# First RMSNorm of a hybrid decoder layer turned and scaled by one product, low-rank products begun on half the tokens, and expert ranks counted by a product

**Profile.** How to read it: one execution, slowest core, us unless ns; L and a number is a source line. 1 busy time by engine, 2 the same in 40 slices (tenths; PEclk the granted TensorE clock), 3 DMA queues, 4 the chain that set the end, 5 groups by cost and what they waited for, 6 DMA issues and landing times. The chain is left out here.

```text
span 2773.1 us, 37781 instructions
## 1 busy us (share of the span) xinstructions
PE 2648.1 (95%) x16257; PEld 1443.4 (52%) x16257; DVE 1019.4 (37%) x1643; ACT 546.5 (20%) x891; POOL 54.5 (2%) x63
## 2 busy tenths in 40 slices
PE   7999999999999999999999999999999599999996
PEld 4546556455546455465544497654445344444342
DVE  3443353635253453533126602436533511111113
ACT  3221221212131212211004215431100000000001
POOL 0000000000000000000000000000000000000002
PEclk9999999999999999999999999999999699999998
DMA  4111212120121212122253262235253689999997
GB/s 130 43 39 35 56 30 77 25 79 15 47 56 47 58 33 67 28 59 65 62 190 106 77 227 89 94 99 169 80 181 114 245 335 425 426 427 389 428 427 299
DMA packets 237123, 407.59 MB, mean 147 GB/s; under 512 B 65441, under 2 KB 188699, under 8 KB 224667
## 3 DMA queue, kind: packets, MB, share of 16 engines
q1 hardware_dynamic: 208848, 334.75, 33.8%
q10 hardware_dynamic: 22491, 49.94, 4.8%
q0 software_dynamic: 5616, 20.45, 1.9%
HBM read 330.02 MB, written 68.78 MB: 144 GB/s over the span
## 5 line engine op out<-in xcount | busy, mean ns | idle before, releaser
L568 PE MATMUL rwkv_pp<-mix_hT,rwkv_side_w 128*128 128x512 f32 x1024 | 482.1, 607 | 5.3 <-ACT rwkv_side_z L916 1.9
L534 PE MATMUL rwkv_pp<-mix_hT,rwkv_wt 128*128 128x512 f32 x768 | 334.9, 594 | 8.1 <-DVE rwkv_y_out L1161 4.1
L568 PEld LDWEIGHTS rwkv_pp<-mix_hT,rwkv_side_w 128*128 128x128 f32 x1024 | 183.7, 190 | 197.3 <-issue 183.0
L2607 PE MATMUL own_pp<-moe_ring,own_xT 128*128 128x512 f32 (+1 forms) x608 | 242.3, 598 | 2.6 <-DVE own_xT L2744 2.6
L534 PEld LDWEIGHTS rwkv_pp<-mix_hT,rwkv_wt 128*128 128x128 f32 x768 | 144.1, 190 | 192.9 <-issue 192.5
L916 ACT ACTIVATE rwkv_side_z<-rwkv_pp 128x512 f32<-128x512 f32 x80 | 47.8, 597 | 581.5 <-PE rwkv_pp L568 462.8
L2607 PEld LDWEIGHTS own_pp<-moe_ring,own_xT 128*128 128x128 f32 (+1 forms) x608 | 94.5, 172 | 112.7 <-issue 109.0
L1420 PE MATMUL qkv_pp<-mix_hT,qkv_w 128*128 128x512 f32 x352 | 152.4, 592 | 0.0
L565 PE MATMUL rwkv_pp<-rwkv_side_w,mix_hT 128*128 128x128 f32 x1024 | 127.8, 280 | 1.6 <-ACT rwkv_side_z L916 1.6
L2630 PE MATMUL own_pp<-moe_ring,own_hidT 128*64 128x512 f32 (+1 forms) x384 | 127.1, 594 | 0.8 <-DVE own_hidT L2755 0.8
L565 PEld LDWEIGHTS rwkv_pp<-rwkv_side_w,mix_hT 128*128 128x128 f32 x1024 | 118.8, 192 | 8.4 <-issue 3.6
(11 more groups left out here) (379 smaller groups left out, 3418.2 us busy)
## 6 DMA issues: line engine op xcount, KB each, us to landing
moe_ring<-moe_w SPq DMA_DIRECT2D x54, 2048.0 KB, 25.9
mix_yAB<-moe_w SPq DMA_DIRECT2D x18, 2048.0 KB, 25.6
mix_hT<-moe_w SPq DMA_DIRECT2D x16, 2048.0 KB, 26.6
rwkv_side_w<-w_in SPq DMA_DIRECT2D x42, 512.0 KB, 4.4
s_z_channel<-rwkv_side_z ACTq DMA_DIRECT2D x64, 256.0 KB, 3.5
rwkv_wt<-w_in SPq DMA_DIRECT2D x24, 512.0 KB, 6.3
s_y<-qkv_vb SPq DMA_DIRECT2D x24, 512.0 KB, 7.7
moe_ring<-moe_w ACTq DMA_DIRECT2D x6, 2048.0 KB, 8.7
```

Source lines behind the costliest of these rows:

```text
L534: mm = pe.matmul(pp[:, bank, :], w[:, kt, :], hT[:, kt, h * HALF:(h + 1) * HALF], start=kt == 0, stop=kt == KT - 1)
L568: mm = pe.matmul(pp[:, side_bank(n), :], side_w[s % 2][:, part, :], hT[:, part, h * HALF:(h + 1) * HALF], start=part == 0, stop=part == KT ...
L2607: mm = pe.matmul(pp[at, bank, :], xT[n % 2][:, kt, at], weights(w, n, h)[0][:, kt, :], start=kt == 0, stop=kt == KT - 1)
```

**Old kernel.**

- time, median of 3 runs: 2780.41 us (2775.2 to 2780.56)
- time of the profiled execution: 2774.91 us
- its span: 2773.1 us
- TensorE (PE) busy: 2648.1 us, 95%
- VectorE (DVE) busy: 1019.4 us, 37%
- ScalarE (ACT) busy: 546.5 us, 20%
- mean granted TensorE clock: 0.982

**Task.**

```python
def rms_norm(x, g):
    y = x * lax.rsqrt(jnp.mean(x * x, axis=-1, keepdims=True) + RMS_EPS)
    return y * g

h = rms_norm(x, norm_mix[l])
proj = h @ w_in[l]                       # holds the low-rank columns: 64 decay, 64 icl, 128 gate
za = token_shift_lerp(za, mu_a[l])       # z + (prev - z) * mu
r, k, v, w_lo, a_lo, g_lo = jnp.split(za, A_SPLITS, axis=-1)
...                                      # RWKV-7, dilated attention, gMLP, merge, w_out
def hierarchical_moe(h, rg, rgb, re, reb, w1, w3, w2):
    gsel = jnp.argmax(glog, axis=-1)     # one group of 8 experts
    top_v, top_i = lax.top_k(elog_g, 2)  # two experts in it
    wts = jax.nn.softmax(top_v, axis=-1) * p_g[:, None]
    ...                                  # each token through its two experts of 32
    hid = jax.nn.silu(xblk @ w1[e]) * (xblk @ w3[e])
    return hid @ w2[e]
```

**Patch.**

- The norm: the tile of x is multiplied as it is by a diagonal matrix of the reciprocal roots, which turns and scales it in one product; VectorE makes the 128x128 diagonal and no longer scales the tile. The rows of small parameters come as one array by one load, put first. ScalarE's square root runs once on a constant ahead of the first tile, and the first two tiles' roots follow their own squares.
- Low-rank products: the products over the first 512 tokens run in the norm block, in parts behind the turns of tiles 5, 6 and 7; those over the last 512 at the head of the RWKV block. The steps behind them go by halves.
- Routing: TensorE also sums the counts as a column; VectorE compares row and column, and a product with ones counts the rank. One step of the slots is fused. The expert of each rank is written down the partitions. Exponents and slots are made before the token list is waited for.
- The overflow list is made on VectorE in the expert block, after the first tile is scaled; the engines wait for it ahead of the extra units.

```diff
...
@@ -147,6 +149,7 @@
     c["slot_back"] = np.tile((np.arange(P) - SLOTS)[None], (P, 1))
     e = np.arange(N_EXPERTS)
     c["rank_key"] = np.tile((np.maximum(STATIC - e, 0) * 4 * T * N_EXPERTS - e)[None], (P, 1))
+    c["rank_col"] = c["rank_key"][0][p % N_EXPERTS][:, None]
     c["expert_ids"] = np.tile(np.arange(N_EXPERTS)[None], (P, 1))
     c["extra_ids"] = np.tile(np.arange(MAX_EXTRA)[None], (P, 1))
     c["token_ids"] = p[:, None] + P * np.arange(NT)[None]
@@ -203,13 +206,14 @@
     return w[:, ds(col, n)].rearrange("(k p) n -> p k n", p=P)
 
 
-def norm_block(nc, k, x, table_rows, ident_d, hT, table, ident, xt, xn, junk, stat, rows, pp, next_loads, next_clears):
+def norm_block(nc, k, x, table_rows, ident_d, hT, table, ident, xt, diag, junk, stat, warm, rows, pp, next_loads, next_clears, next_products):
 
     x_in = [k.sem(f"x_in{t}") for t in range(NT)]
     rows_in = k.sem("rows_in")
     ident_in = k.sem("ident_in")
     table_t = k.sem("table_t")
     table_ok = k.sem("table_ok")
+    warm_in, warm_out = k.sem("warm_in"), k.sem("warm_out")
     squares, roots = k.sem("squares"), k.sem("roots")
     mean, rstd, scaled, moved = (k.sem(f"norm_{n}") for n in ("mean", "rstd", "scaled", "hT"))
     turned = k.sem("norm_turned")
@@ -231,9 +235,10 @@
 
         @block.scalar
         def _(act):
+            act.dma_start(rows, table_rows).then_inc(rows_in, 16)
             act.dma_start(ident[:, :], ident_d).then_inc(ident_in, 16)
-            for row, src in table_rows:
-                act.dma_start(rows[row:row + src.shape[0], :], src).then_inc(rows_in, 16)
+            act.wait_ge(warm_in, 1)
+            act.activation(warm[:, 1:2], warm[:, 0:1], ACT.Sqrt).then_inc(warm_out, 1)
 
             def square(t):
                 act.wait_ge(x_in[t], 16)
@@ -241,12 +246,18 @@
                     act.wait_ge(squares, t)
                 act.activation(junk, xt[t], ACT.Square, accum_out=stat[:, t, 0:1]).then_inc(squares, 1)
 
-            square(0)
-            for t in range(NT):
+            def root(t):
+                act.wait_ge(mean, t + 1)
+                act.activation(stat[:, t, 2:3], stat[:, t, 1:2], ACT.Sqrt).then_inc(roots, 1)
+
+            for t in range(2):
+                square(t)
+                root(t)
+            square(2)
+            for t in range(2, NT):
                 if t + 1 < NT:
                     square(t + 1)
-                act.wait_ge(mean, t + 1)
-                act.activation(stat[:, t, 2:3], stat[:, t, 1:2], ACT.Sqrt).then_inc(roots, 1)
+                root(t)
 
         @block.vector
         def _(dve):
@@ -264,8 +275,11 @@
                 dve.wait_ge(rstd, t + 1)
                 if t >= 2:
                     dve.wait_ge(turned, t - 1)
-                dve.tensor_scalar(xn[t % 2], xt[t], stat[:, t, 2:3], None, ALU.mult).then_inc(scaled, 1)
-
+                if t == 0:
+                    dve.wait_ge(ident_in, 16)
+                dve.tensor_scalar(diag[t % 2], ident[:, :], stat[:, t, 2:3], None, ALU.mult).then_inc(scaled, 1)
+
+            dve.memset(warm[:, 0:1], 1.0).then_inc(warm_in, 1)
             scale(0)
             dve.wait_ge(table_t, 1)
             dve.tensor_copy(table[:, :], prow).then_inc(table_ok, 1)
@@ -278,15 +292,21 @@
         @block.tensor
         def _(pe):
             pe.wait_ge(ident_in, 16)
-            pe.wait_ge(rows_in, 16 * len(table_rows))
+            pe.wait_ge(rows_in, 16)
             pe.transpose(prow, rows, ident[0:N_ROWS, 0:N_ROWS]).then_inc(table_t, 1)
             for t in range(NT):
                 pe.wait_ge(scaled, t + 1)
                 if t >= 2:
                     pe.wait_ge(moved, t - 1)
                 for kt in range(KT):
-                    mm = pe.transpose(bank2(2 * (t % 2))[:, kt * P:(kt + 1) * P], xn[t % 2][:, kt * P:(kt + 1) * P], ident[:, :])
+                    mm = pe.matmul(bank2(2 * (t % 2))[:, kt * P:(kt + 1) * P], xt[t][:, kt * P:(kt + 1) * P], diag[t % 2],
+                                   start=True, stop=True)
                 mm.then_inc(turned, 1)
+                if t * P > HALF:
+                    if t == HALF // P + 1:
+                        pe.wait_ge(moved, HALF // P)
+                        pe.wait_ge(table_ok, 1)
+                    next_products(pe, t - HALF // P - 1)
 
 
 def phase_rwkv(nc, x, table_rows, w_in, w_decay2, a2, g2, cd, hT, table, ident, ya_d, z_channel, z_token, blocks_g, blocks_t, blocks_n, w0, w0_in):
@@ -460,16 +480,30 @@
         def first_clears(pool):
             pool.memset(lw[:, :, :], 0.0).then_inc(cleared, 1)
 
+        def lora_down(pe, j, h, kts):
+            for kt in kts:
+                mm = pe.matmul(pp[:, LORA_BANK[h][j], :], side_w[j][:, kt, :], hT[:, kt, h * HALF:(h + 1) * HALF],
+                               start=kt == 0, stop=kt == KT - 1)
+            if KT - 1 in kts:
+                mm.then_inc(lora_mm, 1)
+
+        def first_products(pe, part):
+            if part == 0:
+                pe.wait_ge(lora_w_in, 32)
+            lora_down(pe, 0, 0, range(3 * part, min(3 * part + 3, KT)))
+            if part == 2:
+                lora_down(pe, 1, 0, range(KT))
+
         flat = TT[:, :, :, :].rearrange("p m a n -> p (m a n)")
         xt = [flat[:, t * D:(t + 1) * D] for t in range(NT - 1)]
         spare = G[:, :, :, :].rearrange("p m a n -> p (m a n)")
-        norm_block(nc, k, x, table_rows, cd["ident"], hT, table, ident, xt + [spare[:, 0:D]], [spare[:, D:2 * D], Y[:, :]], y_out[:, :], gb[:, 0:NT, 0:3],
-                   prod[0:N_ROWS, 0:P], pp, first_loads, first_clears)
+        norm_block(nc, k, x, table_rows, cd["ident"], hT, table, ident, xt + [spare[:, 0:D]], [Y[:, u * P:(u + 1) * P] for u in range(2)], y_out[:, :],
+                   gb[:, 0:NT, 0:3], gb[:, NT, 0:2], prod[0:N_ROWS, 0:P], pp, first_loads, first_clears, first_products)
         block = ctx.enter_context(nc.Block())
 
         @block.sync
         def _(sp):
-            sp.wait_ge(lora_mm, 2)
+            sp.wait_ge(lora_mm, 4)
             side_weights(sp, 0)
             side_weights(sp, 1)
             loaded = 2
@@ -538,11 +572,8 @@
             def across(bank, lhsT, rhs, h):
                 return pe.matmul(pp[:, bank, :], lhsT, half(rhs, h), start=True, stop=True)
 
-            pe.wait_ge(lora_w_in, 32)
             for j in range(2):
-                for h in range(2):
-                    mm = project(2 * j + h, side_w[j][:, :, :], h)
-                mm.then_inc(lora_mm, 1)
+                lora_down(pe, j, 1, range(KT))
             pe.wait_ge(const_in, 7 * 16)
 
             def eighths():
...
@@ -847,10 +878,11 @@
         @block.scalar
         def _(act):
             act.wait_ge(lora_dve, 1)
-            for j in range(2):
-                act.wait_ge(lora_mm, j + 1)
-                act.activation(lo[:, j, :], bank2(2 * j), ACT.Copy, scale=lom[:, j:j + 1]).then_inc(lora_act, 1)
-            act.wait_ge(lora_dve, 3)
+            for h in range(2):
+                for j in range(2):
+                    act.wait_ge(lora_mm, 2 * h + j + 1)
+                    act.activation(half(lo[:, j, :], h), pp[:, LORA_BANK[h][j], :], ACT.Copy, scale=lom[:, j:j + 1]).then_inc(lora_act, 1)
+            act.wait_ge(lora_dve, 5)
             act.activation(lo[0:64, 0, :], lo[0:64, 0, :], ACT.Tanh).then_inc(lora_act, 1)
             act.activation(lo[:, 1, :], lo[:, 1, :], ACT.Sigmoid).then_inc(lora_act, 1)
             act.wait_ge(omp_set, 1)
@@ -1028,10 +1060,13 @@
             dve.tensor_scalar(lom[:, :], table[:, mu + 24:mu + 26], -1.0, 1.0, ALU.mult, ALU.add).then_inc(lora_dve, 1)
             dve.tensor_scalar(omp[:, :], table[:, first:first + 8 * N_PAIR], -1.0, 1.0, ALU.mult, ALU.add).then_inc(omp_set, 1)
             for j in range(2):
-                dve.wait_ge(lora_act, j + 1)
-                dve.scalar_tensor_tensor(out=lo[:, j, 1:T], in0=bank2(2 * j)[:, 0:T - 1],
-                                         scalar=table[:, mu + 24 + j:mu + 25 + j], in1=lo[:, j, 1:T],
-                                         op0=ALU.mult, op1=ALU.add).then_inc(lora_dve, 1)
+                dve.wait_ge(lora_act, j + 3)
+                for h in range(2):
+                    n = HALF - h
+                    toks = slice(h * HALF + 1, h * HALF + 1 + n)
+                    dve.scalar_tensor_tensor(out=lo[:, j, toks], in0=pp[:, LORA_BANK[h][j], 0:n],
+                                             scalar=table[:, mu + 24 + j:mu + 25 + j], in1=lo[:, j, toks],
+                                             op0=ALU.mult, op1=ALU.add).then_inc(lora_dve, 1)
             dve.wait_ge(const_in, 7 * 16)
             dve.wait_ge(omp_set, 1)
 
...
@@ -2186,6 +2220,8 @@
         tables = len(ROUTE_TABLES)
         pos = pp[:, 7, 0:NT * N_EXPERTS].rearrange("p (t e) -> p t e", t=NT)
         tot = pp[:, 0, 0:N_EXPERTS]
+        tot_col = pp[0:N_EXPERTS, 2, 0:N_EXPERTS]
+        rank_pp = pp[:, 3, 0:N_EXPERTS]
         table_pp = pp[:, 1, 0:NB + 1]
 
         def bank2(b):
```

(94 more changed lines are left out.)

**Predicted.** The prediction took the kernel as bound by TensorE (95% busy). About 5 us from the first norm and 5.5 us from routing summed to 10.5 us, 2780.4 to 2770 us, range 2763 to 2777.

**Effect.** About level: a run takes 0.46% less time than it did.

The changed kernel takes 2764.19 us (median of 4, 2762.72 to 2767.43) against 2780.3 us for the kernel before on the same chip; the ratio is 0.9954, with a 95% interval of 0.994 to 0.9967. It is faster, by about 12.8 us by the ratio (0.0046 x 2780.3; the interval reaches from 9.2 to 16.7 us). The two medians by themselves lie 16.1 us apart, but each is the middle of only four executions.

The account below looks back on a forecast made before the run.

Parts of the forecast that it names:

- the right two places: TensorE's waits at the first norm and at the end of routing, the only places said able to give time.
- The first stage: First norm with the low-rank products: these end near 54.5 us instead of 59.5, 5 us gained.
- the first turn at 6 us: First norm: one load of the rows and an early root table put tile 0's turn near 6 us.
- The ranks: End of routing: ranks by product save about 1 us, the fused step 0.45, added column totals cost about 1.5.
- which gather bounds the end of routing: End of routing: the gather issued at 2187.86 us bounds, landing near 2193; about 5.5 us gained.
- the sum: Whole kernel: the gains at the first norm and in routing together give 10.5 us.
- The other side: Norm's products at half rate throughout, low-rank products ending near 67 us, gather late under weight loads: 2786 us; slower 0.05.

**Why the prediction was right, and which of its steps missed.**

The change makes the kernel faster by 0.46% (2780.3 to 2764.19 us, ratio 0.9954, interval 0.994 to 0.9967), about 12.8 us by the ratio, where 10.5 us were forecast. The main cause is shown, stage by stage: two places where TensorE had waited became shorter. The first norm with the low-rank products ends 4.6 us sooner (the k projection starts at 54.77 us instead of 59.34), and from the last choice of experts to the experts' first turn 4.8 us less pass (30.59 instead of 35.38). With the norm and the low-rank products alone changed the kernel gained 6.4 us by its ratio of 0.9977 (0.9967 to 0.9988), with routing alone 5.6 us by 0.998 (0.9968 to 0.9991); within the intervals the two ratios multiply to that of the whole change. The forecast named the right two places and nearly the right lengths; in both a step of it missed, and that the lengths still came out is in part luck.

- **The first stage, forecast at 5 us, gave 4.6.** The forecast let the turns end near 26 us, half of the low-rank products near 40 and the rest near 54.5. With the low-rank products kept out of the norm the last turn ended at 26.8 us; with them, the first half ended at 40.6 and the k projection began at 54.8. A turn by product took 1.95 to 2.05 us a tile, as the two passes of 128 columns elsewhere in the kernel had said, and about 3.8 us for the first tile.
- **A step of it missed: the first turn at 6 us.** It stood at 8.33. The tile of x landed only near 5.1 us, and ScalarE and VectorE had the root ready at 6.9; then the diagonal waited 1.06 us more for the identity, whose load is now issued second, at 1.31 us, and landed near 7.9. Without that wait the turn would have stood near 7.3 (an estimate: the wait taken off the 8.33). Putting the rows first moved the wait from one small load to the other. That the turns still ended close to the forecast was luck: it had allowed 20 us for all eight, and with the low-rank products kept out they took 18.3 (8.56 to 26.82 us), as the second tile was there no slower than the rest.
- **Where the first stage's gain comes from.** With all low-rank products back behind the norm, the k projection started at 55.95 us. So 3.4 of the 4.6 us are the norm's: its first move stood at 12.36 us instead of 14.00, and its moves followed at 2.07 us instead of 2.32, as VectorE makes a 128x128 diagonal in 0.29 us where it scaled a tile in 0.75. Only 1.2 us are the overlap's, and they are the wait of TensorE at the change of blocks, 1.58 us without the overlap and 0.32 us with it.
- **The ranks, forecast to come out about even, did.** The rank is there 1.0 us sooner behind the key, as forecast. The added column totals make the key 1.0 us later, not 1.5, since they stand behind the passes that ended just as the last choice did (0.96 us and 0.32 us of them are in the timeline). Read from these lengths, the rank by product bought nothing here, and the fused step bought 0.5 us; neither was run alone.
- **A second step missed: which gather bounds the end of routing.** The forecast took the first gather's landing, near 2193 us, and 5.5 us of gain; 4.8 were measured. In the changed kernel the first gather was in at 2192.2 us, and the experts' first turn came at 2194.78, 0.4 us behind the landing of the second (issued at 2189.39, 5.0 us on its way). The experts' block begins only when GpSimd is done with the routing block, and its last work there is the second gather; the first turn itself waits in the program for the first gather alone. In all of the five traces with the changed routing the turn stood 0.39 to 0.45 us behind the second landing, while behind the end of that gather's issue it stood 4.3 to 4.8 us. Before, the second gather was in at 2194.7 as well, but VectorE went on until 2198.4, and the turn came at 2198.95.
- **Why moving the list bought little.** With the overflow list back at the end of routing, VectorE ended 7.1 us behind the token list instead of 1.8, and the experts' first turn still came 0.4 us behind the second gather. What had to leave was the 3.7 us by which VectorE had reached past that gather. With the three wide steps for the experts of the ranks (1.23, 1.22 and 1.22 us) replaced and the exponents made sooner, VectorE ended 7.1 us behind the list instead of 11.4, which was enough. The list's 5 us cost only the 1.1 us by which the gather itself came later beside them.
- **What the sum left out.** 4.6 and 4.8 make 9.4 us, inside the interval of 9.2 to 16.7 us but below the 12.8. The forecast held that only two places could give time, and a third did: between the last expert unit's products and the final sums TensorE waited 2.7 us instead of 5.9. The wait was 2.67 to 2.71 us in all five traces of kernels with the changed norm, with or without the changed routing, and 5.84 to 6.23 us in the three with the norm as before. Part of it is lost again, to the gathers of the experts' results: from the start of the last unit's last products to the end there are 51.7 to 52.6 us in the five and 53.1 to 54.1 in the three, on average 1.6 us less. The profile names nothing that TensorE waited for there ("issue"), and why it goes with the norm stays open. With it the sum is 11.0 us. The stretch from the experts' first turn to those last products took 517.7 to 519.6 us with the changed routing and 518.6 to 521.1 without, and that from the k projection to the last choice 2102 to 2109 us; neither sets changed and unchanged kernels apart.
- **The other side.** The products did not run at half rate throughout: only the first tile took as long as 3.8 us, and from 15 to 28 us the granted clock is 1.00 after, where it was 0.67 before. Nor did the gathers land late under the weight loads: they took 4.2 and 5.0 us, where they had taken 4.4 and 5.2.

**What to carry to other kernels.**

Before work is moved away from the end of a block, look for what holds the block's end next: here the 3.7 us of work past the second gather's landing were worth their length, and the 5 us of list work ahead of it 1.1 us. Where a sum is turned into a product, count the passes that it adds: here the added totals gave back, in the same wait, the 1.0 us that the product saved. Work moved under another stage saves only the gaps it fills, here one wait of 1.3 us. And judge a change of half a per cent by the lengths of its stages in several traces: one profile of each kernel gave 7.5 us here, the times 12.8.

**What the runs showed of the hardware.**

In these traces a gather on GpSimd took longer to issue while VectorE worked through wide operations with two inputs in SBUF: 1.77 and 1.53 us beside the steps of the overflow list, 1.08 and 0.94 us with the list moved away, and in the kernel before 1.34 us beside such a step and 0.94 us beside a reduction, which has one input. The Trainium skill, page "SBUF — State Buffer", section "Who interferes with whom", says that a VectorE instruction with two SBUF inputs contends with a GpSimd instruction that reads SBUF; these traces agree, and the price here was up to 0.7 us a gather.

The routing block, whose last work on GpSimd is an indirect load, ended only when the data had landed, about 4 us behind the end of GpSimd's issue (in the changed kernel the issue was over at 2190.3 us, the data were in at 2194.4, and ScalarE and TensorE both began the next block at 2194.75 to 2194.78). In five traces the next block's first product stood 0.39 to 0.45 us behind that landing.
